# Down product of layer one's experts: tokens as rows, context rows in four column groups, quarter-row scatter

## The diff under test

In `ffn(0)` the hidden activations `HD` become the stationary operand of the down product and the weights stream: 16 products of 512 columns give the latent rows in `ps` 6 and 7. The 32 context rows are computed in four column groups of the array: group g takes output features 256g to 256g+255 and writes partitions 32g to 32g+31 of `ps` 0, in 32 products of 256 columns. `OT`, its copies on ScalarE and the output transposes go. The context output is thus 128 partitions of 256 elements, scattered to `xres` seen as quarter rows, with indices 4t+g that the routing stage makes. Both halves of the down weights are now loaded after the whole down product of the expert before.

```diff
         def load_down(e, l, i, h, over):
             if over and l == 0:
-                e.wait_ge(S("ff_dn"), i * 8 + (4 * (h + 1) - 8 + HEAD))
+                e.wait_ge(S("ff_dn"), i * 3 + HEAD)
...
         def route(l):
...
-                    e.transpose(ps[0:CAPC, 6, 64:80], VL[32:48, 0:CAPC], ident[32:48, 32:48])
-                    mm = e.transpose(ps[0:CAPC, 6, 80:96], IF[32:48, 0:CAPC], ident[32:48, 32:48])
+                    e.transpose(ps[:, 6, 64:80], VL[32:48, :], ident[32:48, 32:48])
+                    mm = e.transpose(ps[:, 6, 80:96], IF[32:48, :], ident[32:48, 32:48])
...
-                    dve.did(e.tensor_copy(IF[32:48, 0:CAPC], IX[32:48, 0:CAPC]))
+                    dve.step(e, e.tensor_copy(IF[32:48, 0:CAPC], IX[32:48, 0:CAPC]))
+                    for v in (VL, IF):
+                        dve.did(e.tensor_copy(v[32:48, CAPC:].rearrange("p (g t) -> p g t", t=CAPC),
+                                              v[32:48, 0:CAPC].unsqueeze(1).broadcast_to([NE, 3, CAPC])))
...
+                    dve.did(e.scalar_tensor_tensor(CQ, ps[:, 6, 80:96], 4.0, K("quarter"), ALU.mult, ALU.add))
...
         def ffn(l):
+            quarters = xres.rearrange("t (g c) -> (t g) c", g=4)
...
-                for s in range(2):
-                    e.dma_start(G2[:, s, :], modd[2 * l + s, 5 * D:6 * D].partition_broadcast(P)).then_inc(S("ff_g2"), 16)
+                e.dma_start(G2, modd[2 * l + 1, 5 * D:6 * D].partition_broadcast(P)).then_inc(S("ff_g2"), 16)
+                for g in range(0 if l else 4):
+                    e.dma_start(G2C[32 * g:32 * g + 32], modd[0, 5 * D + 256 * g:5 * D + 256 * g + 256].partition_broadcast(32)).then_inc(S("ff_g2"), 16)
...
-                    e.indirect_dma_start(out=dst, out_offset=bass.IndirectOffsetOnAxis(ap=cs_[0:CAPC], axis=0), in_=OC[0:CAPC], in_offset=None,
+                    e.indirect_dma_start(out=quarters, out_offset=bass.IndirectOffsetOnAxis(ap=cs_, axis=0), in_=OC, in_offset=None,
                                          compute_op=ALU.add).then_inc(S("ff_st"), 16)
...
             def pe(e):
-                    for d in range(8):
-                        if d % 4 == 0:
-                            e.wait_ge(S(f"ff_wd{d // 4}"), (i + 1) * 16 + 16 * E0)
-                        if d >= 2:
-                            e.wait_ge(S("ff_ot"), b8 + (d - 1) + HEAD)
+                    for h in range(2):
+                        e.wait_ge(S(f"ff_wd{h}"), (i + 1) * 16 + 16 * E0)
                         for k in range(KD):
-                            mm = e.matmul(ps[:, 6 + d % 2, 0:tw], wd[:, k, d * P:(d + 1) * P], HD[:, k, 0:tw], start=k == 0, stop=k == KD - 1)
+                            mm = e.matmul(ps[:, 6 + h, :], HD[:, k, 0:CAPL], wd[:, k, 512 * h:512 * h + 512], start=k == 0, stop=k == KD - 1)
                         mm.then_inc(S("ff_dn"), 1)
-                    e.wait_ge(S("ff_ot"), b8 + 8 + HEAD)
...
-                    for d in range(8):
-                        e.transpose(ps[:, d // 4, P * (d % 4):P * (d % 4) + P], OT[:, d, 0:CAPL], ident)
-                    for d in range(8):
-                        mm = e.transpose(ps[0:CAPC, 6 + d // 4, P * (d % 4):P * (d % 4) + P], OT[:, d, CAPL:CAP], ident)
-                    mm.then_inc(S("ff_bt"), 1)
+                    for k in range(KD):
+                        for g in range(4):
+                            mm = e.matmul(ps[32 * g:32 * g + 32, 0, 0:256], HD[:, k, CAPL:CAP], wd[:, k, 256 * g:256 * g + 256],
+                                          start=k == 0, stop=k == KD - 1, skip_group_check=True, tile_position=(0, 32 * g))
+                    mm.then_inc(S("ff_dn"), 1)
...
             def sc_columns(e):
-                    e.wait_ge(S("ff_bt"), i + E0 + HEAD)
-                    for d in range(8):
-                        e.wait_ge(S("ff_dn"), b8 + (d + 1) + HEAD)
-                        e.activation(OT[:, d, 0:tw], ps[:, 6 + d % 2, 0:tw], ACT.Copy).then_inc(S("ff_ot"), 1)
...
             def ve(e):
-                    e.wait_ge(S("ff_bt"), i + (E0 + 1) + HEAD)
+                    e.wait_ge(S("ff_dn"), i * 3 + (2 + HEAD))
                     e.wait_ge(S("ff_add"), i + E0 + HEAD)
-                    e.scalar_tensor_tensor(OL, ps[:, 0:2, :].rearrange("p b c -> p (b c)"), gl, G2[:, 1, :], ALU.mult, ALU.mult)\
+                    e.scalar_tensor_tensor(OL, ps[:, 6:8, :].rearrange("p b c -> p (b c)"), gl, G2, ALU.mult, ALU.mult)\
                      .then_inc(S("ff_ol"), 1)
-                    e.scalar_tensor_tensor(OC[0:CAPC], ps[0:CAPC, 6:8, :].rearrange("p b c -> p (b c)"), gc[0:CAPC], G2[0:CAPC, 0, :],
-                                           ALU.mult, ALU.mult).then_inc(S("ff_ol"), 1)
+                    e.wait_ge(S("ff_dn"), i * 3 + (3 + HEAD))
+                    e.scalar_tensor_tensor(OC, ps[:, 0, 0:256], gc, G2C, ALU.mult, ALU.mult).then_inc(S("ff_ol"), 1)
```

More of the change, by code:

```diff
@@ L48, in consts @@
         "mhalf": np.full((P, 80), -0.5),
-        "heads": s // DH == t // DH, "pick": s % 32 == np.arange(2)[None],
+        "quarter": np.broadcast_to(s // CAPC, (P, NE)), "heads": s // DH == t // DH, "pick": s % 32 == np.arange(2)[None],
         "mask0": np.where(s <= t, 0.0, NEG), "mask1": np.where(s >= t, 0.0, NEG),
@@ L1890, in load_down @@
             if over and l == 0:
-                e.wait_ge(S("ff_dn"), i * 8 + (4 * (h + 1) - 8 + HEAD))
+                e.wait_ge(S("ff_dn"), i * 3 + HEAD)
             elif over:
-                e.wait_ge(S("ff_dn"), i * 2 + (8 * NE + h - 1 + HEAD))
+                e.wait_ge(S("ff_dn"), i * 2 + (3 * NE + h - 1 + HEAD))
             v = a["ex_w_down"][l].rearrange("e (k p) n -> e p k n", p=P)
@@ L1898, in build @@
         GL, GC = small[:, 0:16], small[:, 16:32]
-        IG, IS, CG = (small[:, 32 + 16 * n:48 + 16 * n].bitcast(U32) for n in range(3))
+        IG, IS, CG, CQ = (small[:, 32 + 16 * n:48 + 16 * n].bitcast(U32) for n in range(4))
         def route(l):
@@ L1984, in ve @@
                 if l == 0:
-                    dve.did(e.tensor_copy(GC[0:CAPC, :], ps[0:CAPC, 6, 64:80]))
+                    dve.did(e.tensor_copy(GC, ps[:, 6, 64:80]))
+                    dve.did(e.scalar_tensor_tensor(CQ, ps[:, 6, 80:96], 4.0, K("quarter"), ALU.mult, ALU.add))
                     dve.did(e.tensor_copy(CG[0:CAPC, :], ps[0:CAPC, 6, 80:96]))
@@ L2004, in ffn @@
             wg, wu, wd = EXPERT_W
-            G2 = V(0, (2, D))
+            G2, G2C = V(1024, (D,)), V(0, (256,))
             XL, XC = V(2048, (D,)), V(3072, (D,))
             tw = CAP if l == 0 else CAPL
-            XT, HD, OT = (V(4096 + 1280 * n, (KD, CAP)) for n in range(3))
-            OL, OC = V(7936, (D,)), V(8960, (D,))
+            XT, HD = (V(4096 + 1280 * n, (KD, CAP)) for n in range(2))
+            OL, OC = V(7936, (D,)), V(8960, (256,))
             SG = [V(9984 + CAP * n, (CAP,)) for n in range(2)]
@@ L2048, in scatter @@
                 if l == 0:
-                    e.tensor_copy(cs_[0:CAPC], c1(CG, CAPC)).then_inc(S("ff_iy"), 1)
+                    e.tensor_copy(cs_, c1(CQ)).then_inc(S("ff_iy"), 1)
                 e.wait_ge(S("ff_iy"), (i + 1) * ixn + ix0)
@@ L2096, in expert @@
                         turn(e, i + 1)
-                    e.wait_ge(S("ff_ot"), b8 + HEAD)
                     e.wait_ge(S("ff_hd"), b8 + 8 + HEAD)
                     e.wait_ge(S("ff_ol"), i * ixn + ix0 + HEAD)
-                    for d in range(8):
-                        if d % 4 == 0:
-                            e.wait_ge(S(f"ff_wd{d // 4}"), (i + 1) * 16 + 16 * E0)
-                        if d >= 2:
-                            e.wait_ge(S("ff_ot"), b8 + (d - 1) + HEAD)
+                    for h in range(2):
+                        e.wait_ge(S(f"ff_wd{h}"), (i + 1) * 16 + 16 * E0)
                         for k in range(KD):
-                            mm = e.matmul(ps[:, 6 + d % 2, 0:tw], wd[:, k, d * P:(d + 1) * P], HD[:, k, 0:tw], start=k == 0, stop=k == KD - 1)
+                            mm = e.matmul(ps[:, 6 + h, :], HD[:, k, 0:CAPL], wd[:, k, 512 * h:512 * h + 512], start=k == 0, stop=k == KD - 1)
                         mm.then_inc(S("ff_dn"), 1)
-                    e.wait_ge(S("ff_ot"), b8 + 8 + HEAD)
                     if not last:
                         e.wait_ge(S("ff_xt"), (i + 2) * ixn + ix0)
-                    for d in range(8):
-                        e.transpose(ps[:, d // 4, P * (d % 4):P * (d % 4) + P], OT[:, d, 0:CAPL], ident)
-                    for d in range(8):
-                        mm = e.transpose(ps[0:CAPC, 6 + d // 4, P * (d % 4):P * (d % 4) + P], OT[:, d, CAPL:CAP], ident)
-                    mm.then_inc(S("ff_bt"), 1)
+                    for k in range(KD):
[3 more added lines that the diff above has]
+                    mm.then_inc(S("ff_dn"), 1)
                 def rows(i, last):
@@ L2128, in rows @@
                         mm.then_inc(S("ff_gu"), 1)
-                    e.wait_ge(S("ff_ot"), b2 + (w0 + HEAD))
```

(27 more changed lines are left out.)

## What the kernel has to compute

```python
def _expert_choice_ffn(h, router_w, w_gate, w_up, w_down):      # 16 experts, D = D_EXPERT = 1024
    cap = EC_CAPACITY * n // N_EXPERTS                           # 128 latent rows, 32 context rows
    aff = jax.nn.softmax((h @ router_w).astype(jnp.float32), axis=-1)
    gate, idx = lax.top_k(jnp.swapaxes(aff, 1, 2), cap)
    xs = h[bidx, idx]
    hid = jax.nn.silu(jnp.einsum('becd,edf->becf', xs, w_gate)) * jnp.einsum('becd,edf->becf', xs, w_up)
    out = jnp.einsum('becf,efd->becd', hid, w_down) * gate[..., None].astype(h.dtype)
    return jnp.zeros_like(h).at[bidx, idx].add(out)
...
x = x + g2 * _expert_choice_ffn(...)
ctx = ctx + cg2 * _expert_choice_ffn(...)                        # first layer only
```

## The kernel as it stood

| | |
|---|---|
| median of 3 runs | 4708.68 us (4708.41 to 4715.35) |
| the profiled execution | 4710.51 us, span 4708.7 us |
| granted TensorE clock, mean over the span | 0.891 |
| PE busy | 4053.9 us (86%) |
| PE weight loads busy | 2915.4 us (62%) |
| DVE / ACT / POOL busy | 1523.2 / 1017.5 / 678.3 us |
| L2091 gate and up products of `ffn(0)`, PE | 561.2 us, 4096 instructions |
| L2106 down product of `ffn(0)`, PE | 282.4 us, 2048 instructions |
| L2127 and L2143, gate and up, and down product of `ffn(1)`, PE | 444.6 us x1024 and 222.4 us x512 |

### Its profile

One profiled execution on the slowest core, in us unless ns is written; L12 is line 12 of the kernel. 1 busy time (PEld: TensorE's weight loads), 2 busy tenths in 40 slices (PEclk: granted clock), 3 DMA queues, 4 the chain that ended last, 5 costly groups with the idle time before them and its releaser, 6 DMA issues. The chain is left out here.

```text
span 4708.7 us, 54219 instructions
## 1 busy us (share of the span) xinstructions
PE 4053.9 (86%) x21820; PEld 2915.4 (62%) x21820; DVE 1523.2 (32%) x3085; ACT 1017.5 (22%) x2081; POOL 678.3 (14%) x820
## 2 busy tenths in 40 slices
PE   8999559779989689999997899458689885999998
PEld 3467458646664389999997468447356543444444
DVE  1011666655551411111111101766555514011111
ACT  2100221256651001111111200231466610000000
POOL 0000456410000000001010000555300000000000
PEclk9999755789999799999999999656799997999999
DMA  6433000000004357777774200000000033799896
GB/s 206 135 125 123 21 28 1 13 1 1 1 5 159 123 193 253 253 244 247 241 242 152 70 20 24 29 11 1 13 1 1 1 147 127 272 311 328 308 314 208
DMA packets 311377, 582.99 MB, mean 124 GB/s; under 512 B 28566, under 2 KB 63702, under 8 KB 310182
## 3 DMA queue, kind: packets, MB, share of 16 engines
q1 hardware_dynamic: 300456, 542.90, 32.8%
q0 software_dynamic: 10752, 37.75, 3.7%
HBM read 542.71 MB, written 37.91 MB: 123 GB/s over the span
## 5 line engine op out<-in xcount | busy, mean ns | idle before, releaser
L2091 PE MATMUL ps<-arena 128*128 128x160 f32 x4096 | 561.2, 300 | 3.7 <-DVE arena L2184 3.7
L2091 PEld LDWEIGHTS ps<-arena 128*128 128x128 f32 x4096 | 558.9, 191 | 4.0 <-issue 3.8
L2127 PE MATMUL ps<-arena 128*128 128x512 f32 x1024 | 444.6, 595 | 2.9 <-DVE arena L2184 2.9
L545 PE MATMUL ps<-arena 128*128 128x256 f32 (+3 forms) x1856 | 384.0, 368 | 0.0
L1635 PE MATMUL ps<-arena 96*128 96x512 f32 (+1 forms) x800 | 334.9, 555 | 50.9 <-ACT arena L1385 48.4
L545 PEld LDWEIGHTS ps<-arena 128*128 128x128 f32 x1856 | 332.4, 191 | 63.1 <-issue 20.9
L2127 PEld LDWEIGHTS ps<-arena 128*128 128x128 f32 x1024 | 195.4, 191 | 249.2 <-issue 249.2
L1385 ACT ACTIVATE arena<-ps,small 128x512 f32<-128x512 f32 (+1 forms) x400 | 275.9, 696 | 315.4 <-DVE small L1554 300.1
L489 PE MATMUL ps<-arena 128*128 128x512 f32 (+1 forms) x896 | 337.6, 536 | 2.4 <-DMA arena<-in_w_in 2.4
L1238 PE MATMUL ps<-arena 64*128 64x64 f32 (+1 forms) x2160 | 227.0, 403 | 90.9 <-POOL arena L1001 65.4
L2106 PE MATMUL ps<-arena 128*128 128x160 f32 x2048 | 282.4, 300 | 0.8 <-issue 0.8
(11 more groups left out here) (333 smaller groups left out, 4505.0 us busy)
## 6 DMA issues: line engine op xcount, KB each, us to landing
arena<-in_ex_w_gate SPq DMA_DIRECT2D x64, 2048.0 KB, 7.8
arena<-in_ex_w_up SPq DMA_DIRECT2D x64, 2048.0 KB, 12.7
arena<-in_ex_w_down SPq DMA_DIRECT2D x64, 2048.0 KB, 9.8
arena<-in_ada_w SPq DMA_DIRECT2D x42, 1024.0 KB, 7.1
arena<-in_w_in SPq DMA_DIRECT2D x20, 512.0 KB, 4.8
arena<-nmd SPq DMA_DIRECT2D x36, 256.0 KB, 3.3
xnd<-arena SPq DMA_DIRECT2D x18, 512.0 KB, 2.8
arena<-in_w_out SPq DMA_DIRECT2D x4, 2048.0 KB, 10.4
```

Source lines behind the costliest of these rows:

```text
L545: mm = e.matmul(ps[:, 4 + m % nb, c0:c1], hT[:, k, j * P:(j + 1) * P], tview(n)[:, k, c0:c1], start=k == 0, stop=k == KD - 1)
L2091: mm = e.matmul(ps[:, 3 + f % 3, 256 * n:256 * n + tw], w[:, k, f * P:(f + 1) * P], XT[:, k, 0:tw], start=k == 0, stop=k == KD - 1)
L2127: mm = e.matmul(ps[:, 2 + 2 * h + n, :], XT[:, k, 0:P], w[:, k, 512 * h:512 * h + 512], start=k == 0, stop=k == KD - 1)
```

## Expected

TensorE was taken to bound layer one's expert stage: 2.3 us less per expert, 37 us over 16, plus 2 to 3 us at the stage's end, less about 1 us in routing, gave 4670 us, range 4656 to 4698.

## Measured

The kernel now needs 0.77% less time.

| | before | after |
|---|---|---|
| median, same chip | 4709.95 us (4 runs) | 4674.24 us (4 runs, 4670.91 to 4678.34) |
| ratio | | 0.9923, 95% interval 0.9905 to 0.9940 |
| the profiled execution | 4710.51 us, span 4708.7 us | 4670.91 us, span 4669.1 us |
| granted TensorE clock, mean | 0.891 | 0.889 |
| PE / PE weight loads busy | 4053.9 / 2915.4 us | 4024.9 / 2740.1 us |

The change makes the kernel 35.7 us faster by the medians; the ratio of the runs, 0.9923, gives 0.77%, and its interval lies clear of 1.

A forecast was written before the change was run, and what follows sets the result against it.

The forecast's parts named there:

- TensorE is the bound in that stage: Expert stage of layer one: experts follow with hardly a gap on TensorE, 19.9 us from down product to next gate product.
- The latent part runs at the second layer's pace, 13.90 us: Latent rows of the new down product: 32 instructions of 512 columns, as layer two runs already, in 13.90 us.
- The context part takes 3.7 us: Context rows of the new down product: 64 instructions of 256 columns at half of 0.116 us each, 3.7 us.
- The sum: 17.6 us in place of 19.9 per expert: Latent plus context part, start of down product to next gate product: 2.3 us less per expert, 37 us over 16.
- 2 to 3 us at the end of the stage, about 1 us lost in routing: Earlier latent scaling and scatter, shorter context scaling: 2 to 3 us gained once; routing's added copies give about 1 us back.
- Later down loads and the wider scatter cost nothing: Expert loop: no cost, as the next gather starts over 20 us early and down weights wait for gate and up.
- The way to a slower kernel: Context part: less overlap at 256 columns, 6.8 us in pairs or 13.7 us in sequence (4830 us); chance of slower 0.10.

## Looking back

### Why the prediction was right

The main cause, shown: TensorE bounds the expert stage of layer one, and the change takes 2.30 us of work and wait off it per expert, 36.8 us over 16 experts. What went are the output transposes and the wait for ScalarE's last copy before them, 2.4 us; the new products cost some 0.1 us more than the old. Leaving only these (15 of the 16 transposes) out of the old kernel took 2.33 us off the period of an expert and gave 4669.75 us against 4707.87, a ratio of 0.9921, where the whole change has 0.9923 (4674.24 us against 4709.95). The new products cost nearly the same as the old ones only because four column groups work side by side: with the context rows computed without groups the kernel took 4846.33 us.

- **TensorE is the bound in that stage, and ScalarE's copies and VectorE's scaling are off the path.** Held. TensorE's busy time is 867.75 of the stage's 885.78 us after the change, 896.65 of 924.69 before. Busy time alone does not prove a bound, but this does: with the context rows computed without groups, 10.26 us more of TensorE's work per expert made the stage 164.3 us longer, 16 times as much. ScalarE lost 38.9 us of work in the stage without an effect of its own: the kernel that kept its copies and left out only the transposes and the wait has the same period, 53.95 against 53.98 us.
- **The latent part runs at the second layer's pace, 13.90 us.** 13.93 us measured, but part of this agreement is luck. The 13.90 us is the whole length of the row, with the end of its last instruction, which the next product's row overlaps. From its start at 4120.89 to the next product's, the same work in the second layer takes 13.73 us. The change pays 0.2 us more, in two late steps: the second instruction of the part starts 0.53 us after the first, and the context part 0.52 us after the last, where 0.43 is usual. The prediction's sum had nothing for them, and the 0.17 us that it counted too much covered them.
- **The context part takes 3.7 us, as four column groups run side by side.** 3.59 us measured. A product in four groups elsewhere in the kernel, at 0.116 us for an instruction of 512 columns, was the right precedent, and halving it for 256 columns held. The Trainium skill, "TensorE: Matmul & The Clock Gate", section "Why this matters for your kernels", says of products with few output rows that each should go to its own column group to run concurrently; the trace agrees, 64 instructions of 256 columns in four groups in 3.59 us, where the same columns without groups took 13.85.
- **The sum: 17.6 us in place of 19.9 per expert, 37 us over 16.** 17.52 in place of 19.92 us. The gate and up products behind it, which the prediction left as they were, take 34.88 us in place of 34.78, so that an expert saves 2.30 us and not 2.40, 36.8 us over 16.
- **2 to 3 us at the end of the stage, about 1 us lost in routing.** 2.2 us gained in the trace. The 1 us in routing did not come. TensorE waits 37.38 us for VectorE there where it waited 36.95, 0.4 us lost, but the wait for the first gathered rows fell from 9.35 to 8.39 us, and from the router's transposes to the first transposes of the expert stage it is 48.19 us where it was 48.71. Why the first rows come earlier was not tested. The traces with the old routing have 48.38 to 48.71 us for this, those with the new 48.19 to 48.46.
- **Later down loads and the wider scatter cost nothing.** They cost nothing, though the landing of the scatters did get worse, 8.3 us of waiting in place of 4.2: the gather behind them still starts 20 us before its rows are needed.
- **The way to a slower kernel, that groups overlap only in pairs as the two instructions of a float32 product use one group: 6.8 us, or 13.7 us without overlap.** It did not come. The two instructions don't hold the other groups back: with four groups in turn the part took 3.59 us. Other orders of the same products come near both prices, and both lose the gain: two groups in turn took 6.21 us (4721.72 us in all, the kernel before beside it 4710.72), one group after another 11.43 us (4790.58 us in all). Without column groups it was 13.85 us (4846.33 us in all). So the gain hung on the loop order. The precedent has its groups in turn as well, and the prediction relied on that without saying so.

The forecast of 4670 us was 4 us below the median of 4674.24; by the two profiled runs the difference is 39.6 us, by the medians 35.7. That gap is within the kernels' own spread (4708.41 to 4715.35 and 4670.91 to 4678.34).

### What to carry to other kernels

Where TensorE is the bound, price the two layouts of a product by streamed columns, and add the transposes that each needs. Here the old product streams 128 x 160 = 20,480 columns, the new one 32 x 512 and, four groups side by side, 64 x 256 / 4, which is 20,480 too. They cost nearly the same, 17.5 and 17.6 us, and the layout whose output needed no transposing won by the transposes and the wait before them, 2.3 us net. A remainder of 32 rows is only cheap as stationary operand if four column groups share it; a part that streamed for 13.85 us alone took 3.59 us in four groups. Put the groups in the inner loop: the same products with the group loop outside took 11.43 us and turned a gain of 36 us into a loss of 83 (4790.58 us against 4707.87, a single run).

### What was not expected of the hardware

Column groups don't run in a strict order of the queue. In the changed kernel, stretches of 0.05 us within the context part (stretch, length, then busy us and, in brackets, how many instructions touch the stretch, of PE and of the weight loads, granted clock, DMA share, GB/s):

```profile
2202.71:2202.76 0.05, 0.05 (x4) 0.05 (x8) 1.00 0.00 0
...
2202.86:2202.91 0.05, 0.05 (x8) 0.05 (x4) 1.00 0.00 0
2202.91:2202.96 0.05, 0.05 (x8) 0.05 (x4) 1.00 0.00 0
...
2203.01:2203.06 0.05, 0.05 (x8) 0.00 (x0) 1.00 0.00 0
2203.06:2203.11 0.05, 0.05 (x8) 0.04 (x4) 1.00 0.00 0
```

Instructions start four at a time, within 0.02 us of one another, every 0.216 us, though the two of a product stand next to each other in one group. With the loops exchanged, so that all 16 instructions of a group come before the next group's, the first four of a group started among the last four of the group before. Both fit an engine that lets other groups' instructions pass a few waiting ones; how far it looks was not measured by itself.

Going between the shapes of the array has a small price, about 0.1 us at a step. The context part's first instruction starts 0.52 us after the last of the latent part, where 0.43 is usual. Behind the context part the first gate product comes some 0.1 us late, and the second starts 0.24 us after it where 0.14 is usual; that is the 0.10 us by which the gate and up products got longer. The kernel whose context rows are computed without column groups, in instructions of 32 stationary columns too, shows the same 0.52 and 0.24 us, so it isn't the running side by side that costs them. The Trainium skill, "TensorEngine Tiling (Array Packing)", section "Tiling Modes", says that a change of tiling mode drains the engine; the late steps agree with that, and put its price here at some 0.1 us going in and 0.2 us coming out, an estimate from these starts.
